# Cross attention of a decoder trunk: tile 0 is issued ahead of tile 1

### What is the reference?

```python
def cross_attention(xn, memn, w_q, w_kv, w_o, q_gain, k_gain):
    B_, S_, _ = xn.shape
    M = memn.shape[1]
    q = rmsnorm((xn @ w_q).reshape(B_, S_, H_X, XHEAD_DIM), q_gain)       # 4 heads of 128
    k, v = _split(memn @ w_kv, (H_X * XHEAD_DIM, H_X * XHEAD_DIM))        # 256 memory tokens
    k = rmsnorm(k.reshape(B_, M, H_X, XHEAD_DIM), k_gain)
    v = v.reshape(B_, M, H_X, XHEAD_DIM)
    s = jnp.einsum('bshd,bmhd->bhsm', q, k) * XHEAD_DIM ** -0.5
    p = jax.nn.softmax(s, axis=-1)
    o = jnp.einsum('bhsm,bmhd->bshd', p, v)
    return o.reshape(B_, S_, H_X * XHEAD_DIM) @ w_o

for l in range(2):
    x = x + merged_mixers(x)                                   # three token mixers, gates, projection
    x = x + cross_attention(rmsnorm(x), rmsnorm(mem), ...)
    x = x + (swiglu(rmsnorm(x)) if l == 0 else moe_swiglu(rmsnorm(x)))   # dense, then 2 of 8 experts
```

### Which lines change?

In each layer: tile 0's queries are turned inside tile 1's first query product, and tile 0's scores are made between tile 1's two query products. Turning tile 0's probabilities and its attention output follow tile 1's scores, and then tile 0's output product begins, in banks 0 and 1 instead of 6 and 2. Between its two halves tile 1's probabilities are turned, and tile 1's attention output is made inside the second half. Tile 1's output product goes to banks 6 and 7. ScalarE's and VectorE's lists are put in the matching order; no instruction's work is changed.

```diff
         def pe_queries(pe, l):
             s, blk = blocks["xq", l], blk0["xq", l]
+
+            def turn_first(pe, _):
+                pe_query_T(pe, l, 0)
             for i in range(TT):
                 wait_evac(pe, blk - 1, i)
                 for h in range(2):
...
-                    ins = pe_tile_slot(pe, s + h, i, ps[:, LIN + i, :], 4 * h, h == 0, h == 1, x_lo, hi=o_hi, lo=o_lo)
+                    ins = pe_tile_slot(pe, s + h, i, ps[:, LIN + i, :], 4 * h, h == 0, h == 1, x_lo, hi=o_hi, lo=o_lo,
+                                       between=turn_first if i == 1 and h == 0 else None)
                     if i == 1:
                         ins.then_inc(sem("mm_done"), 1)
                         if h == 0:
-                            pe_query_T(pe, l, 0)
+                            pe.wait_ge(sem("x_kT"), l + 1)
+                            pe_cross_scores(pe, l, 0)
...
-        def pe_cross_out(pe, l, i, heads):
-            for h in heads:
+        def pe_cross_out(pe, l, i):
+            pe.wait_ge(sem("x_pT_dve"), 2 * l + i + 1)
+            pe.wait_ge(sem("x_pT_act"), 2 * l + i + 1)
+            for h in range(4):
                 for m in range(2):
                     ins = pe.matmul(psXO[:, i, h, :], xv_n[:, m, h * P:(h + 1) * P],
                                     xPT[:, m, h, i * P:(i + 1) * P], start=m == 0, stop=m == 1)
-            return ins
+            ins.then_inc(sem("xo_T"), 1)
 
         def pe_cross(pe, l):
-            pe.wait_ge(sem("x_kT"), l + 1)
-            pe_cross_scores(pe, l, 0)
             pe_query_T(pe, l, 1)
             pe_cross_scores(pe, l, 1)
             pe_cross_probs_T(pe, l, 0)
-            pe.wait_ge(sem("x_pT_dve"), 2 * l + 1)
-            pe.wait_ge(sem("x_pT_act"), 2 * l + 1)
-            pe_cross_out(pe, l, 0, (0, 1, 2, 3)).then_inc(sem("xo_T"), 1)
-            pe_cross_probs_T(pe, l, 1)
-            pe.wait_ge(sem("x_pT_dve"), 2 * l + 2)
-            pe.wait_ge(sem("x_pT_act"), 2 * l + 2)
-            pe_cross_out(pe, l, 1, (0, 1, 2, 3)).then_inc(sem("xo_T"), 1)
+            pe_cross_out(pe, l, 0)
 
         def xo_acc(b, i):
-            return ps[:, (2 if b else LIN) + i, :]
+            return ps[:, (LIN if i else 0) + b, :]
...
         def pe_xo(pe, l):
             s = blocks["xo", l]
+
+            def out_second(pe, _):
+                pe_cross_out(pe, l, 1)
             for i in range(TT):
                 pe.wait_ge(sem("xo_H"), 2 * l + i + 1)
                 for b in range(2):
+                    between = None
+                    if b and i == 0:
+                        pe_cross_probs_T(pe, l, 1)
+                        between = out_second
+                    elif b and l == L - 1:
+                        between = pe_logits
                     pe_tile_slot(pe, s + b, i, xo_acc(b, i), 0, True, True, ("xo_L", 2 * l + i + 1) if b == 0 else None,
-                                 between=pe_logits if l == L - 1 and i and b else None) \
+                                 between=between) \
                         .then_inc(sem("mm_done" if i else "tile0_done"), 1)
```

The lists of ScalarE and VectorE after the change (their instructions are those of before, put into functions by tile):

```diff
+        def act_cross(act, cnt, l):
+            s = blocks["xq", l]
+            act_query_squares(act, l, 0)
+            act_query_T(act, l, 0)
+            act_split_to(act, cnt, s + 3)
+            act_cross_exps(act, l, 0)
+            act_query_squares(act, l, 1)
+            act_query_T(act, l, 1)
+            act_cross_probs_T(act, l, 0)
+            act_cross_out_hi(act, l, 0)
+            act_cross_exps(act, l, 1)
+            act_split_to(act, cnt, s + 4)
             act.activation(warm, ident[:, 0:1], ACT.Silu)
+            act_cross_probs_T(act, l, 1)
+            act_cross_out_hi(act, l, 1)
...
         def dve_cross(v, cnt, l):
+            s = blocks["xq", l]
+            dve_query(v, l, 0)
+            dve_query_root(v, l, 0)
             dve_cross_max(v, l, 0)
+            dve_query(v, l, 1)
             dve_cross_probs(v, l, 0)
+            dve_query_root(v, l, 1)
+            dve_cross_probs_T(v, l, 0)
             dve_cross_max(v, l, 1)
             dve_split_to(v, cnt, s + 3)
+            dve_cross_out_lo(v, l, 0)
             dve_cross_probs(v, l, 1)
+            dve_cross_probs_T(v, l, 1)
+            dve_split_to(v, cnt, s + 4)
+            dve_cross_out_lo(v, l, 1)
```

More of the change, by code:

```diff
@@ L1563, in act_mixers, with act_query_squares @@
             act_sigmoid(act, l, 2)
[L1565 to L1581, removed]
+        def act_query_squares(act, l, i):
+            wait_evac(act, blk0["xq", l], i)
+            for h in range(4):
+                ins = act.activation(sc[:, 5120 + h * P:5120 + (h + 1) * P], xq_n[:, i, h * P:(h + 1) * P], ACT.Square,
+                                     accum_out=ss[:, 4 * i + h:4 * i + h + 1])
+            ins.then_inc(sem("xq_squares"), 1)
@@ L1582, in act_cross, with act_query_T, act_cross_exps @@
+        def act_query_T(act, l, i):
+            act.wait_ge(sem("x_queries_T"), 2 * l + i + 1)
+            act.activation(headsT[:, 0:4, i * P:(i + 1) * P], ps[:, i, :].rearrange("p (h s) -> p h s", h=4), ACT.Copy) \
+                .then_inc(sem("x_qT"), 1)
+        def act_cross_exps(act, l, i):
+            act.wait_ge(sem("x_max"), 2 * l + i + 1)
+            for g in range(4 * i, 4 * i + 4):
                 ins = act.activation(xP[:, g, :], psX[:, g, :], ACT.Exp, bias=negm[:, g:g + 1], scale=rstd[:, g:g + 1],
@@ L1583, in act_cross @@
                                      accum_out=rsum[:, g:g + 1])
[L1584 to L1587, removed]
-            act.activation(warm, ident[:, 0:1], ACT.Silu)
-            act_split_to(act, cnt, s + 4)
-            act.wait_ge(sem("x_probs_T"), 2 * l + 2)
-            act.activation(xPT[:, 0, :, P:S], psXT[1][:, 0, :, :], ACT.Copy).then_inc(sem("x_pT_act"), 1)
@@ L1592, in act_cross, with act_cross_probs_T @@
[L1592 to L1595, removed]
+            ins.then_inc(sem("x_exps"), 1)
+        def act_cross_probs_T(act, l, i):
+            act.wait_ge(sem("x_probs_T"), 2 * l + i + 1)
+            act.activation(xPT[:, 0, :, i * P:(i + 1) * P], psXT[i][:, 0, :, :], ACT.Copy).then_inc(sem("x_pT_act"), 1)
@@ new lines, in act_cross_out_hi @@
+        def act_cross_out_hi(act, l, i):
+            act.wait_ge(sem("xo_T"), 2 * l + i + 1)
+            act.activation(hT_hi[:, 0:4, i * P:(i + 1) * P], psXO[:, i, :, :], ACT.Copy).then_inc(sem("xo_H"), 1)
+        def act_cross(act, cnt, l):
[10 more added lines that the diff above has]
+            act_split_to(act, cnt, s + 4)
+            act.activation(warm, ident[:, 0:1], ACT.Silu)
+            act_cross_probs_T(act, l, 1)
+            act_cross_out_hi(act, l, 1)
@@ L1922, in dve_cross_probs, with dve_query @@
                 .then_inc(sem("x_probs"), 1)
-        def dve_cross(v, cnt, l):
[L1925 to L1936, removed]
+        def dve_query(v, l, i):
+            if i == 0:
+                v.wait_ge(sem("tile0_done"), blk0["xq", l] + 1)
+            else:
+                v.wait_ge(sem("mm_done"), blocks["xq", l] + 2)
+            v.tensor_scalar(xq_n[:, i, :], ps[:, LIN + i, :], norm_rs[:, 4 + i:5 + i], None, ALU.mult).then_inc(sem("evac"), 1)
@@ new lines, in dve_query_root, with dve_cross_probs_T, dve_cross_out_lo @@
+        def dve_query_root(v, l, i):
+            v.wait_ge(sem("xq_squares"), 2 * l + i + 1)
+            dve_rsqrt(v, f"xq{i}", P)
+            v.drain()
+        def dve_cross_probs_T(v, l, i):
+            v.wait_ge(sem("x_probs_T"), 2 * l + i + 1)
+            v.tensor_copy(xPT[:, 1, :, i * P:(i + 1) * P], psXT[i][:, 1, :, :]).then_inc(sem("x_pT_dve"), 1)
+        def dve_cross_out_lo(v, l, i):
+            v.wait_ge(sem("xo_H"), 2 * l + i + 1)
+            c = slice(i * P, (i + 1) * P)
+            v.tensor_tensor(hT_lo[:, 0:4, c], psXO[:, i, :, :], hT_hi[:, 0:4, c].bitcast(F32), ALU.subtract) \
+                .then_inc(sem("xo_L"), 1)
@@ L1937, in dve_cross @@
+        def dve_cross(v, cnt, l):
+            s = blocks["xq", l]
+            dve_query(v, l, 0)
+            dve_query_root(v, l, 0)
             dve_cross_max(v, l, 0)
-            v.wait_ge(sem("xq_squares"), 2 * l + 2)
-            dve_rsqrt(v, "xq1", P)
-            v.drain()
+            dve_query(v, l, 1)
             dve_cross_probs(v, l, 0)
+            dve_query_root(v, l, 1)
+            dve_cross_probs_T(v, l, 0)
             dve_cross_max(v, l, 1)
             dve_split_to(v, cnt, s + 3)
-            v.wait_ge(sem("x_probs_T"), 2 * l + 1)
@@ L1945, in dve_cross @@
-            v.tensor_copy(xPT[:, 1, :, 0:P], psXT[0][:, 1, :, :]).then_inc(sem("x_pT_dve"), 1)
+            dve_cross_out_lo(v, l, 0)
             dve_cross_probs(v, l, 1)
[L1947 to L1955, removed]
+            dve_cross_probs_T(v, l, 1)
```

### Where does the old version spend its time?

The page is one execution under the profiler, slowest core; times in us unless marked ns, Lnnn a source line. Parts: engine busy times, 40 slices in busy tenths (PEclk is TensorE's granted clock), DMA queues, the critical chain, the costliest instruction groups (busy, mean ns, idle before and its releaser), DMA issues.

```text
span 1753.9 us, 22594 instructions
## 1 busy us (share of the span) xinstructions
PE 1701.8 (97%) x7816; PEld 1368.0 (78%) x7816; DVE 1388.7 (79%) x1367; ACT 1103.8 (63%) x1076; POOL 96.7 (6%) x73
## 2 busy tenths in 40 slices
PE   7999999999999899899999999999999999999999
PEld 5777777888777687768888888888888888888876
DVE  5789866544477987678898888888888888888897
ACT  4646455444355454557777777777777777777765
POOL 1000200000001002010000000000000000000540
PEclk9999999999999999989999999999999999999999
DMA  8533594554445346259999999999999999999985
GB/s 293 212 117 127 192 353 160 203 191 173 153 178 183 121 139 237 111 208 380 367 386 356 366 386 360 365 393 356 370 388 363 385 364 367 381 365 367 410 343 192
DMA packets 74113, 498.14 MB, mean 284 GB/s; under 512 B 8256, under 2 KB 9024, under 8 KB 17872
## 3 DMA queue, kind: packets, MB, share of 16 engines
q1 hardware_dynamic: 66560, 467.60, 70.3%
q0 software_dynamic: 7360, 29.87, 4.6%
q10 hardware_dynamic: 144, 0.03, 0.0%
HBM read 481.73 MB, written 15.73 MB: 284 GB/s over the span
## 4 chain that ended last, share of the span: by engine, by line
PE 85%; DVE 7%; ACT 3%; DVEq 2%; issue 2%; DMA 1%; ACTq 0%; SPq 0%
PE ps L588 26%; PE ps L582 26%; PE ps L578 26%; DVE w_lo L416 2%; PE ps L811 1%; DVE w_lo L1029 1%; ACT w_hi L411 1%; DMA raw<-in_layer_tiles 1%; PE ps L508 1%; PE ps L1355 1%; DVEq L1683 1%; DVE st L1680 1%; PE ps L1278 0%; PE ps L855 0%; PE ps L1291 0%
## 5 line engine op out<-in xcount | busy, mean ns | idle before, releaser
L1029 DVE TENSOR_TENSOR w_lo<-raw,w_hi 128x2048 fp32r<-128x2048 f32 x168 | 391.6, 2332 | 66.1 <-ACT w_hi L946 65.8
L578 PE MATMUL ps<-w_hi,hT_hi 128*128 128x512 f32 (+1 forms) x1520 | 427.1, 403 | 11.2 <-ACT hT_hi L550 5.2
L1029 DVE TENSOR_TENSOR w_lo<-z,w_hi 128x2048 fp32r<-128x2048 f32 x168 | 386.8, 2304 | 45.8 <-ACT w_hi L946 44.7
L588 PE MATMUL ps<-w_lo,hT_hi 128*128 128x512 f32 (+1 forms) x1520 | 412.9, 394 | 7.2 <-DVE w_lo L416 7.1
L582 PE MATMUL ps<-w_hi,hT_lo 128*128 128x512 f32 (+1 forms) x1520 | 413.5, 395 | 1.1 <-DVE hT_lo L557 0.9
L946 ACT ACTIVATE w_hi<-z 128x2048 fp32r<-128x2048 f32 x168 | 321.7, 1916 | 43.8 <-PE ps L588 38.9
L588 PEld LDWEIGHTS ps<-w_lo,hT_hi 128*128 128x128 f32 x1520 | 283.9, 189 | 77.0 <-DVE w_lo L416 9.9
L582 PEld LDWEIGHTS ps<-w_hi,hT_lo 128*128 128x128 f32 x1520 | 284.3, 189 | 69.9 <-DVE hT_lo L557 2.1
L946 ACT ACTIVATE w_hi<-raw 128x2048 fp32r<-128x2048 f32 x168 | 321.0, 1912 | 24.4 <-PE ps L588 24.4
L578 PEld LDWEIGHTS ps<-w_hi,hT_hi 128*128 128x128 f32 x1520 | 272.6, 190 | 68.9 <-ACT hT_hi L550 6.0
L416 DVE TENSOR_TENSOR w_lo<-raw,w_hi 128x2048 fp32r<-128x2048 f32 (+2 forms) x111 | 244.4, 2207 | 77.2 <-ACT w_hi L411 75.1
(11 more groups left out here) (295 smaller groups left out, 1001.0 us busy)
## 6 DMA issues: line engine op xcount, KB each, us to landing
z<-in_moe_tiles SPq DMA_DIRECT2D x168, 1024.0 KB, 6.9
raw<-in_moe_tiles SPq DMA_DIRECT2D x168, 1024.0 KB, 6.8
raw<-in_layer_tiles SPq DMA_DIRECT2D x68, 1024.0 KB, 4.9
raw<-in_dense_tiles SPq DMA_DIRECT2D x33, 1024.0 KB, 4.8
rows_of_experts<-z POOLq DMA_DIRECT2D x1, 8704.0 KB, 40.7
raw<-in_layer_tiles SPq DMA_DIRECT2D x8, 512.0 KB, 3.5
z<-rows_of_experts POOLq DMA_DIRECT2D x8, 512.0 KB, 9.4
rows_of_experts<-z POOLq DMA_DIRECT2D x7, 512.0 KB, 7.9
```

Of the source, the lines that this page charges most:

```text
L578: pe.matmul(acc, hi[:, k, cols], wh, start=start and j == 0, stop=False)
L588: ins = pe.matmul(acc, hi[:, k, cols], wl, start=False, stop=stop and j == len(hk) - 1)
L1029: v.tensor_tensor(w_lo[:, ring, :], moe_raw(p), w_hi[:, ring, :].bitcast(F32), ALU.subtract) \
```

### What were the times without the change?

| what | value |
|---|---|
| time, median of 3 runs | 1758.1 us |
| time of the profiled execution | 1755.48 us |
| its span | 1753.9 us |
| TensorE (PE) busy | 1701.8 us, 97% |
| VectorE (DVE) busy | 1388.7 us, 79% |
| ScalarE (ACT) busy | 1103.8 us, 63% |
| bytes moved, mean rate | 498.14 MB, 284 GB/s |
| granted clock of TensorE, mean | 0.991 |

### What was predicted before the run?

TensorE was taken to bound the kernel nearly everywhere, waiting for the softmax in the two cross attentions. Saving 3.2 us in each of two layers, 6.4 us, from 1758.1 gave about 1751.7 us, range 1748.0 to 1755.2.

### Did it help?

New time over old: 0.9938, so faster.

The changed kernel takes 1745.51 us (median, 1743.64 to 1748.16) where the kernel before took 1756.58 us in the same comparison (1754.97 to 1758.16): ratio 0.9938, 95% interval 0.9928 to 0.9948, so 11.1 us faster. Measured again with experiment e5 it was 1747.35 against 1756.17 us, ratio 0.9948 (0.9932 to 0.9965), 8.8 us. The profiled execution of the change took 1748.16 us, the slowest of its six, with a span of 1746.6 us. The forecast was 1751.7 us in 1748.0 to 1755.2, a gain of 6.4 us counted from 1758.1 us: the direction was right, the gain was forecast too small.

What follows compares the result with a forecast made beforehand.

Steps and rivals of the forecast that it cites:

- What bounds the kernel, and that the gain shifts everything behind: Whole kernel: TensorE bounds it nearly everywhere, so work behind the cross attentions shifts whole, 2 x 3.2 = 6.4 us.
- the term per layer, 3.2 us: Each layer's cross attention: tile 1's last output product starts about 4 us sooner, taken as 3.2 us.
- The idle term: Layer 0's cross attention: reordering cuts TensorE's idle time from 7.5 to about 5.3 us.
- The clock term: Tile 0's attention output: its 16 products take about 2.05 us at full clock instead of 3.75.
- The deduction of 0.8 us: Each cross attention: about 4 us counted as only 3.2, since part of the low clock may move onto the output products.
- The step that tile 0's softmax starts 2.7 us sooner: Layer 0's cross attention: tile 0's maximum starts at about 253.6 instead of 256.29, its exponentials about 2.7 us sooner.
- The way to a slower time: Tile 0's second output product: tile 1's chain stalls TensorE, clock halves, about 1763 us; chance of slower 0.04.

Runs made afterwards that it cites:

- e5: The changed kernel with no edit, run again for a second trace against the kernel before: 1747.35 against 1756.17 us, ratio 0.9948.

### Why the prediction had the direction right and the size too small

**What bounds the kernel, and that the gain shifts everything behind: right.** In both layers TensorE waited for the softmax, and behind the cross attention it is busy 976.29 of 980.00 us, so what is saved ahead arrives at the end. In two pairs of executions traced before and after, TensorE's last group of products (it combines the experts' outputs) starts 9.21 and 7.89 us sooner.

**The main cause.** The output product of tile 0 no longer stands behind tile 1's root, maximum and exponentials. Measured from tile 1's first query product to tile 1's second output product, the two layers took 35.26 + 34.03 = 69.29 us before (69.07 in a second execution) and 61.90 and 60.19 us in two executions after, so 7.2 to 9.1 us of a gain measured at 11.1 and 8.8 us. With TensorE's waits filled by idle transposes, so that the clock stayed full in the attention stretches of both orders, the old order took 1752.71 us and the new one 1745.77: 6.9 us are the order itself. The filling alone made the old order 4.4 us faster (ratio 0.9975, 0.9965 to 0.9985) and the new order no faster (1745.77 us, against 1745.51 and 1747.35 us for the unfilled change in two comparisons; the intervals overlap): the rest of the gain, about 4 us, is the clock.

**The step that failed: the size of the term per layer, 3.2 us.** The prediction counted 7.5 us of idle TensorE falling to 5.3 us in layer 0, and full clock instead of half for the attention output, together about 4 us, and then took off 0.8 us because the low clock might move onto the output products. Measured in layer 0: idle time 7.49 to 3.90 us, and 1.7 us of busy time from the clock, together 5.30 us. In layer 1 it was 2.09 us in one execution and 3.8 us in the other. So the two layers together gave 7.4 and 9.1 us, not 6.4. The forecast time was further off than the gain because it started from 1758.1 us, and the kernel before took 1756.58 us in the comparison.

- The idle term was undersized by 1.4 us in layer 0: idle time fell by 3.6 us and not by 2.2. The prediction had the first output product start at about 266 us; it started at 265.13. Of the five waits left, the longest is 1.2 us. Which of its waits the prediction had too long stays open, since it gave only their sum. The clock term, 3.75 us falling to 2.05 for tile 0's attention output, came out as forecast.
- The deduction of 0.8 us for a low clock that moves onto the output products was for nothing in layer 0, whose clock stayed at 1.00. In layer 1 the clock fell in one of two executions, and then ahead of the output products, over tile 1's scores and tile 0's turned probabilities. In one execution the granted clock fell from 1.00 to 0.50 (1.2 GHz) soon after 717 us, behind 3.1 us (713.67 to 716.72) in which TensorE did no more than four transposes; layer 1's stretch took 31.94 us. In another execution of the same kernel, with the same gaps, it stayed at 1.00 (2.4 GHz) and the stretch took 30.24 us:

```profile
717.00:722.00 5.00, 4.26 (x16) 3.31 (x15) 2.20 (x13) 0.60 (x1) 0.00 (x0) 0.66 0.00 0
```

```profile
717.00:722.00 5.00, 4.21 (x31) 3.75 (x30) 3.80 (x14) 0.60 (x1) 0.00 (x0) 1.00 0.00 0
```

  These are the same 5 us of the two executions, columns window, us, busy of PE, PEld, DVE, ACT, POOL, granted clock, DMA share, GB/s: the clock is 0.66 and 1.00, and TensorE gets through 16 instructions in the one and 31 in the other. The Trainium skill, page TensorE: Matmul & The Clock Gate, section Part 1 (The HAM clock gate), says that how busy TensorE has been recently sets its clock. The same section says that the number of slow products at a kernel's start varies between runs of the same kernel. The two executions agree with both, 1.7 us apart on this stretch, here in the middle of a kernel.

**The step that tile 0's softmax starts 2.7 us sooner: right in itself, worth nothing alone.** Its maximum did start 3.04 us sooner (253.25 instead of 256.29 us), 2.70 us of it measured from tile 1's first query product. The prediction gave tile 1's query copy as what it stood behind; the row names the scores, for which VectorE waited 0.97 us. But with only that half of the change (scores inside the query product, the rest as before) the kernel took 1757.14 us, ratio 1.0001 (0.9991 to 1.0011): ScalarE copied tile 0's probabilities only after tile 1's exponentials, at 265.35 us where with the whole change it is 261.65, and TensorE waited 4.34 us for them. With only the other half (tile 0's copies and output product ahead of tile 1's, its scores as late as before) it took 1751.22 us, ratio 0.9966 (0.9952 to 0.9980). The halves give 0 and 5.9 us apart, and 8.8 to 11.1 us together: the second half alone leaves a wait of 2.83 us for tile 0's probabilities in layer 0, with half clock behind it (the next 16 products take 3.79 us), and the early scores take both away.

**The way to a slower time did not come.** It was that tile 1's chain holds up TensorE in the middle of tile 0's second output product. Inside that product tile 1's attention output ran without a wait in both layers (271.63 and 731.28 us), and ahead of it, where tile 1's probabilities are turned, TensorE was busy for 0.87 us of the microsecond from 268 to 269 us in layer 0 and 0.86 from 728 to 729 us in layer 1.

**What stays open.** The attention stretches account for 7.2 to 9.1 us. Behind them, from the end of layer 1's stretch to the last combining product, the traces show no gain: 1001.64 and 1000.20 us before, 1000.22 and 1001.67 us after. Where the part up to the experts was 1.5 us shorter, TensorE later waited 1.3 us for the transfer of the experts' rows, and once for 2.1 us instead of 0.9 at most for an operand that VectorE makes. The span ended 8.77 and 8.47 us after the start of the last combining product in the two traced executions of the change, and 6.82 to 6.88 us after it in the traces of the six other kernels and executions, one of them the new order with its waits filled; no row shows a reason. The traced executions of the change were also among its longest (1748.16 us is the highest of six, 1747.59 the second highest of four). So the traced pairs differ by 7.3 and 6.3 us of span, less than the medians' 11.1 and 8.8 us, and where the medians' further microseconds lie is not shown.

### What carries over to other kernels?

When two tiles share in-order engines, starting one tile's chain earlier is worth nothing while a later step of it is queued behind the other tile's chain; move that later step first, then the start. Where rows show half clock behind a wait of the matmul engine, add what the work behind it loses to the wait itself: here the 16 products behind a wait of 3.2 us took 3.75 us instead of 2.05. To separate waiting from clock, fill the waits with idle transposes (transposes whose result nothing reads) that end before the wait does, in the old order and in the new one. And look for a transfer that the earlier work can run into: here a stretch that became 1.5 us shorter was followed by a wait of 1.3 us for one.

### What did the runs show of the hardware?

- Idle transposes in the waits of the old order kept the granted clock at 1.00 where it had been 0.57 over 8 us, and alone saved 4.4 us of 1757. An engine doing nothing useful shortened the kernel.
- Time at half clock is not its price. In the old order layer 0 had a granted clock of 0.57 over 8 us, that is 0.43 / 0.5 x 8 = 6.9 us at half clock, and filling the waits shortened the stretch by 2.25 us. About 1.9 us of the low clock (from 264.6 to 266.49 us) lay over a wait and cost nothing there; an estimate from the rest, 5.0 us of work at half clock, is 2.5 us. The same page of the Trainium skill (TensorE: Matmul & The Clock Gate, Terms) puts the penalty at about the throttled time times (1 - K/N), where K/N is the granted share of the clock, here 0.5; an estimate by it is 6.9 x 0.5 = 3.4 us. Here the measured 2.25 us decides: by that rule idle time counts as lost too.
